# Slab-contiguous weights, value slabs gated by token tiles, state stores on ScalarE, four shift copies per group

## The diff under test

The host lays every weight out so that a slab is one contiguous block, with one contiguous row of 16 KB or more for each partition, in place of rows of 1 KB (2 KB for `w_out`) with a stride. The four value slabs, issued at once before, now each wait for a token tile to have landed (tiles 0, 2, 4 and 6), and token tiles 4 to 8 no longer wait for slabs. The store of the new sample state moves from SyncE's queue to ScalarE's. Four shift copies per group, each writing 128 partitions, take the place of 16 that write 32 each; the channel order of the convolution constants follows. The cost model's figures for DMA change, a small ScalarE operation is put in at the start, and one VectorE copy (`indb`) moves later.

```diff
-                dur = o.nb / (250e3 if qn == "pool" else 325e3)
+                dur = o.nb / 400e3
                 both = max(0.0, server[other] - t0)
-                if qn == "pool":
-                    dur = dur / 0.16 if dur / 0.16 <= both else dur + both * 0.84
+                sh = 0.72 if qn == "pool" else 0.28
+                dur = dur / sh if dur / sh <= both else dur + both * (1.0 - sh)
...
-    w_in = dt("w_in", [D, 6144], F32, kind="ExternalInput").ap()
+    w_in = dt("w_in", [24, 128, 4096], F32, kind="ExternalInput").ap()
...
-            return op(eng, fn, rd, wr, cost=(1.1 if eng == "pool" else 0.08), key=key, nb=nb, ndma=1, prio=prio,
+            return op(eng, fn, rd, wr, cost=(1.1 if eng == "pool" else 0.4), key=key, nb=nb, ndma=1, prio=prio,
...
+        op("act", lambda e: e.activation(out=rs16.f[:, 0:1], in_=vcol(V_GMIX), func=AF.Square), [vec.r], [rs16.r], cost=.2)
+        op("act", lambda e: e.activation(out=rs16.f[:, 0:1], in_=rs16.f[:, 0:1], func=AF.Ln, bias=EPS),
+           [rs16.r], [rs16.r], cost=.2, aset=2)
...
-            dma("sp", x.f[0:n, :], xall[row:row + n, :], wr=[x.r], key=kx, nb=n * 8192,
-                after=after)
+            xop.append(dma("sp", x.f[0:n, :], xall[row:row + n, :], wr=[x.r], key=kx, nb=n * 8192))
...
-            wbop.append(dma("pool", w3(wb[i], 256), w_in_v[:, :, c0:c0 + 256], wr=[wb[i].r], key="wb%d" % i,
-                            nb=2.1e6))
+            dma("pool", wb[i].b, w_in[c0 // 256], wr=[wb[i].r], key="wb%d" % i, nb=2.1e6, after=after)
...
-        vslab = [stream_wb(2048 + i * 256) for i in range(4)]
-        gate = [None, None, None, None, 0, 0, 1, 1, 1]
         for ti, (t0, n) in enumerate(ptiles):
-            prep(ti, t0, n, xTp3, xTp.s(ti), t0, False, 2094 if ti == 8 else None,
-                 () if gate[ti] is None else [wbop[gate[ti]]])
-            if ti == 6:
-                dma("sp", cst.f[:, 128:NCST], cst_d[:, 128:NCST], wr=[cst.s("rest")], key="cst", nb=425e3)
...
+            prep(ti, t0, n, xTp3, xTp.s(ti), t0, False, 2094 if ti == 8 else None)
+        dma("sp", cst.f[:, 128:NCST], cst_d[:, 128:NCST], wr=[cst.s("rest")], key="cst", nb=425e3)
+        vslab = [stream_wb(2048 + i * 256, [xop[2 * i]]) for i in range(4)]
...
-                dma("sp", shn_d[s0:s0 + 8, h].rearrange("s k v -> k s v"), S03, rd=[S0.r],
+                dma("act", shn_d[s0:s0 + 8, h].rearrange("s k v -> k s v"), S03, rd=[S0.r],
...
-                for r in range(4):
-                    for q in range(4):
-                        e.dma_start(out=US3[32 * r:32 * r + 32, q, :],
-                                    in_=u.b[32 * q:32 * q + 32, r:r + 1052]).then_inc(sem, 16)
-            op("sp", shifts, [u.r], [US.r], cost=3.0, key="us%d" % (g % 2), nb=.6e6, ndma=16)
+                for q in range(4):
+                    v = u.b[32 * q:32 * q + 32, 0:1052]
+                    src = bass.AP(v.tensor, v.offset, [v.ap[0], (1, 4), (1, 1052)])
+                    e.dma_start(out=US3[:, q, :], in_=src).then_inc(sem, 16)
+            op("sp", shifts, [u.r], [US.r], cost=2.0, key="us%d" % (g % 2), nb=1.1e6, ndma=4)
...
-            dma("pool", w3(w, 256), w_down_v[:, :, cb * 256:(cb + 1) * 256], wr=[w.r], key="wE%d" % (cb % 2), nb=5.8e6)
+            dma("pool", w.b, w_down[cb], wr=[w.r], key="wE%d" % (cb % 2), nb=5.8e6)
```

More of the change, by code:

```diff
@@ L301, in build_nc @@
     wrep_d = dt("wrep", [120, 1024], F32, kind="ExternalInput").ap()
-    w_in = dt("w_in", [D, 6144], F32, kind="ExternalInput").ap()
[L303 to L306, removed]
+    w_in = dt("w_in", [24, 128, 4096], F32, kind="ExternalInput").ap()
+    w_out = dt("w_out", [4, 128, 8192], F32, kind="ExternalInput").ap()
+    w_gate = dt("w_gate", [NFF // 2, 128, 4096], F32, kind="ExternalInput").ap()
+    w_up = dt("w_up", [NFF // 2, 128, 4096], F32, kind="ExternalInput").ap()
+    w_down = dt("w_down", [8, 128, NFF * 256], F32, kind="ExternalInput").ap()
     y_d = dt("y", [1024, D], F32, kind="ExternalOutput").ap()
@@ L313, in build_nc @@
     hscr = dt("hscr", [1024, D], F32).ap()
[L315 to L319, removed]
     with ExitStack() as es:
@@ L470, in transpose16, with prep @@
                    [vec.r], [dreg], px=[b], cost=.16 + 8 * n / 900.0)
-        def prep(i, row, n, dst3, dreg, t0, on_act, extra=None, after=()):
+        def prep(i, row, n, dst3, dreg, t0, on_act, extra=None):
             x = xinp[i % 5] if i < 9 else xin[i % 3]
@@ L493, in build_nc, with stream_wb @@
         wbi = [0]
-        wbop = []
-        def stream_wb(c0):
+        xop = []
+        def stream_wb(c0, after=()):
             i = wbi[0] % 4
             wbi[0] += 1
-            wbop.append(dma("pool", w3(wb[i], 256), w_in_v[:, :, c0:c0 + 256], wr=[wb[i].r], key="wb%d" % i,
-                            nb=2.1e6))
+            dma("pool", wb[i].b, w_in[c0 // 256], wr=[wb[i].r], key="wb%d" % i, nb=2.1e6, after=after)
             return wb[i], w3(wb[i], 256)
-        vslab = [stream_wb(2048 + i * 256) for i in range(4)]
-        gate = [None, None, None, None, 0, 0, 1, 1, 1]
         for ti, (t0, n) in enumerate(ptiles):
-            prep(ti, t0, n, xTp3, xTp.s(ti), t0, False, 2094 if ti == 8 else None,
-                 () if gate[ti] is None else [wbop[gate[ti]]])
-            if ti == 6:
-                dma("sp", cst.f[:, 128:NCST], cst_d[:, 128:NCST], wr=[cst.s("rest")], key="cst", nb=425e3)
-        op("dve", lambda e: e.tensor_copy(out=indb.b, in_=cst.f[:, C_IND:C_IND + 64]), [cst.s("rest")], [indb.r],
-           cost=.2)
+            prep(ti, t0, n, xTp3, xTp.s(ti), t0, False, 2094 if ti == 8 else None)
+        dma("sp", cst.f[:, 128:NCST], cst_d[:, 128:NCST], wr=[cst.s("rest")], key="cst", nb=425e3)
+        vslab = [stream_wb(2048 + i * 256, [xop[2 * i]]) for i in range(4)]
         for si in range(4):
@@ L1035, in load_wo @@
         def load_wo(i):
-            dma("pool", w3(wo[i], 512), w_out_v[:, :, i * 512:(i + 1) * 512], wr=[wo[i].r], key="wo%d" % i, nb=4.2e6)
+            dma("pool", wo[i].b, w_out[i], wr=[wo[i].r], key="wo%d" % i, nb=4.2e6)
         def sample_hist():
+            op("dve", lambda e: e.tensor_copy(out=indb.b, in_=cst.f[:, C_IND:C_IND + 64]), [cst.s("rest")], [indb.r],
+               cost=.2)
             dma("sp", wrp.f[0:120, :], wrep_d, wr=[wrp.r], key="wrep", nb=490e3)
@@ L1168, in stream_D @@
             wDi[0] += 1
-            dma("pool", w3(wD[i], 256), view[:, :, c0:c0 + 256], wr=[wD[i].r], key="wD%d" % i, nb=2.1e6)
+            dma("pool", wD[i].b, view[c0 // 256], wr=[wD[i].r], key="wD%d" % i, nb=2.1e6)
             return wD[i], w3(wD[i], 256)
@@ L1278, in build_nc @@
         for fp in range(NFF // 2):
-            wg, wgv = stream_D(w_gate_v, fp * 256)
-            wu, wuv = stream_D(w_up_v, fp * 256)
+            wg, wgv = stream_D(w_gate, fp * 256)
+            wu, wuv = stream_D(w_up, fp * 256)
             if fp == 0:
@@ L1437, in _consts @@
     cst[:, C_IDC:C_IDC + 128] = eye - np.float32(1.0 / 128)
-    cst[:, C_M32:C_M32 + 32] = 0.5 * np.tile(eye[0:32, 0:32], (4, 1))
+    cst[:, C_M32:C_M32 + 32] = 0.5 * np.repeat(eye[0:32, 0:32], 4, axis=0)
     return cst
@@ L1471 @@
     cwp = np.concatenate([cw, np.zeros((1, 1024), f32)], axis=0)
-    vecT[:, V_WT:V_WT + 256] = cwp.reshape(8, 4, 8, 4, 32).transpose(1, 4, 2, 3, 0).reshape(128, 256)
+    vecT[:, V_WT:V_WT + 256] = cwp.reshape(8, 4, 8, 4, 32).transpose(4, 1, 2, 3, 0).reshape(128, 256)
     vecT[:, V_W30:V_W30 + 8] = chunks(cw[30])
@@ L1476, with slabs @@
     wrep = np.ascontiguousarray(np.tile(cw[0:30], (4, 1)))
-    w_in0 = np.ascontiguousarray(np.asarray(w_in, f32)[0])
-    w_out0 = np.ascontiguousarray(np.asarray(w_out, f32)[0])
-    w_g0 = np.ascontiguousarray(np.asarray(w_ffn_gate, f32)[0])
-    w_u0 = np.ascontiguousarray(np.asarray(w_ffn_up, f32)[0])
-    w_d0 = np.ascontiguousarray(np.asarray(w_ffn_down, f32)[0])
+    def slabs(w, n):
+        w = np.asarray(w, f32)[0]
+        k, m = w.shape[0] // 128, w.shape[1] // n
+        return np.ascontiguousarray(w.reshape(k, 128, m, n).transpose(2, 1, 0, 3).reshape(m, 128, k * n))
+    w_in0 = slabs(w_in, 256)
+    w_out0 = slabs(w_out, 512)
+    w_g0 = slabs(w_ffn_gate, 256)
+    w_u0 = slabs(w_ffn_up, 256)
+    w_d0 = slabs(w_ffn_down, 256)
     in_maps = []
```

## The program it belongs to

```python
z = _rmsnorm(h, g_mix) @ w_in                     # 2048 -> 6144
q, f, i, og, ga, gb = jnp.split(z, ...)           # 1024 columns each
# group A: gated linear recurrence, 8 heads, key and value dim 128
fgate = lb + (1.0 - lb) * jax.nn.sigmoid(f)
# S_t = diag(f_t) S_{t-1} + k_t v_t^T,  o_t = S_t^T q_t   (k = 1 - fgate, v = i)
o_a = rmsnorm_per_head(o) * hgrn_g * jax.nn.silu(og)
# group B: u = ga * sigmoid(gb); causal depthwise convolution of width 31; group norm; silu
h = h + concat([o_a, o_b]) @ w_out
h = h + (silu(hf @ w_gate) * (hf @ w_up)) @ w_down   # hf = _rmsnorm(h), 2048 -> 5632 -> 2048
# outputs: final RMSNorm of h, new recurrent states, new convolution states
```

## Where the time went without the edit

| what | value |
|---|---|
| time, median of 3 runs | 1762.83 us (lowest 1761.07) |
| the profiled execution: time, span of its slowest core | 1762.6 us, 1760.9 us |
| TensorE matmul busy | 1670.9 us, 95% of the span |
| ScalarE, VectorE, GpSimd busy | 518.5, 513.5, 153.5 us |
| chain of work that ended last | PE 88%, DMA 4%, DVE 2%, ACT 2%, issue 1%, SPq 1% |
| DMA of weights (GpSimd's queue) | 210304 packets, 111.15 MB written, 52.1% of the DMA engines' span |
| DMA of SyncE's queue | 57309 packets, 82.41 MB, 15.2% |

### Profiler output for the unedited kernel

One profiled execution on the slowest core, in us unless ns is written; L12 is line 12 of the kernel. 1 busy time (PEld: TensorE's weight loads), 2 busy tenths in 40 slices (PEclk: granted clock), 3 DMA queues, 4 the chain that ended last, 5 costly groups with the idle time before them and its releaser, 6 DMA issues.

```text
span 1760.9 us, 33110 instructions; the slowest of 8 cores (1748.1 to 1760.9 us)
## 1 busy us (share of the span) xinstructions
PE 1670.9 (95%) x13836; PEld 1186.3 (67%) x13836; DVE 513.5 (29%) x940; ACT 518.5 (29%) x977; POOL 153.5 (9%) x112
## 2 busy tenths in 40 slices
PE   2699999998998979999999999999999999999998
PEld 2587676676664544456666666666666689999997
DVE  3408826567563443432111111111111100000015
ACT  3527537676664765111010010010100101101012
POOL 1000210112222000001010100101010000000000
PEclk9899999999999999989999999999999999999999
DMA  9866556676879934329756659585766466666665
GB/s 217 195 102 133 92 73 96 124 120 124 158 152 194 236 78 112 138 99 137 97 64 81 73 72 132 59 94 60 85 70 75 48 111 94 91 90 91 91 115 195
DMA packets 268048, 196.72 MB, mean 112 GB/s; under 512 B 5211, under 2 KB 256603, under 8 KB 263567
## 3 DMA queue, kind: packets, MB, share of 16 engines
q0 software_dynamic: 210304, 111.15, 52.1%
q1 hardware_dynamic: 57309, 82.41, 15.2%
q10 hardware_dynamic: 288, 1.05, 0.1%
HBM read 271.11 MB, written 27.91 MB: 170 GB/s over the span
## 4 chain that ended last, share of the span: by engine, by line
PE 88%; DMA 4%; DVE 2%; ACT 2%; issue 1%; SPq 1%; POOL 0%; ACTq 0%; DVEq 0%; POOLq 0%
PE PS L634 50%; PE PS L1319 17%; PE PS L1179 6%; PE PS L522 3%; PE PS L554 3%; DMA arena<-w_in 2%; PE PS L717 2%; PE PS L1004 1%; SPq L978 1%; PE PS L1341 1%; PE PS L463 1%; DMA arena<-xall 1%; DMA arena<-arena 1%; PE PS L878 0%; PE PS L1204 0%
## 5 line engine op out<-in xcount | busy, mean ns | idle before, releaser
L634 PE MATMUL PS<-arena 128*128 128x344 bf16 (+4 forms) x6144 | 923.6, 311 | 10.8 <-DVE arena L961 10.0
L634 PEld LDWEIGHTS PS<-arena 128*128 128x128 bf16 x6144 | 596.9, 98 | 317.2 <-issue 13.7
L1319 PE MATMUL PS<-arena 128*128 128x256 bf16 x2816 | 309.0, 273 | 0.0
L1319 PEld LDWEIGHTS PS<-arena 128*128 128x128 bf16 x2816 | 274.9, 98 | 31.8
L1275 DVE TENSOR_TENSOR arena<-PS,arena 128x352 bf16<-128x352 f32 (+1 forms) x132 | 68.6, 520 | 544.5 <-PE PS L634 539.2
L1273 ACT ACTIVATE arena<-PS 128x352 f32<-128x352 f32 (+1 forms) x132 | 60.7, 460 | 554.4 <-PE PS L634 554.4
L1179 PE MATMUL PS<-arena 128*128 128x512 bf16 x512 | 115.0, 384 | 2.0 <-ACT arena L1029 1.7
L1328 ACT ACTIVATE arena<-arena 128x256 bf16<-128x256 f32 x64 | 26.7, 417 | 287.6 <-DVE arena L1326 287.6
L1326 DVE TENSOR_TENSOR arena<-PS,arena 128x256 f32<-128x256 f32 x64 | 27.2, 425 | 257.0 <-PE PS L1319 249.4
L1179 PEld LDWEIGHTS PS<-arena 128*128 128x128 bf16 x512 | 50.3, 99 | 62.5 <-issue 5.8
L345 POOL DMA_DIRECT2D arena<-w_gate x22 | 25.1, 1143 | 707.4 <-PE PS L634 492.8
(11 more groups left out here) (155 smaller groups left out, 1124.8 us busy)
## 6 DMA issues: line engine op xcount, KB each, us to landing
arena<-w_in POOLq DMA_DIRECT2D x32, 1024.0 KB, 12.3
arena<-xall SPq DMA_DIRECT2D x24, 1024.0 KB, 9.8
arena<-w_gate POOLq DMA_DIRECT2D x22, 1024.0 KB, 14.0
arena<-w_up POOLq DMA_DIRECT2D x22, 1024.0 KB, 16.9
arena<-w_down POOLq DMA_DIRECT2D x8, 2816.0 KB, 25.7
arena<-arena SPq DMA_DIRECT2D x128, 65.8 KB, 5.3
arena<-sh SPq DMA_DIRECT2D x16, 512.0 KB, 4.5
shn<-arena SPq DMA_DIRECT2D x16, 512.0 KB, 5.4
```

Of the source, the lines that this page charges most:

```text
L634: ins = e.matmul(ps(b)[:, 0:n], wv[:, k, m * 128:(m + 1) * 128], src3[:, k, c0:c0 + n], start=(k == 0), stop=(k == 15))
L1319: ins = e.matmul(ps(b)[:, 0:256], hm3[:, k, ti * 128:ti * 128 + 128], wv[:, k, :], start=(k == 0), stop=(k == NFF - 1))
```

## Timing with the edit

Change in run time: +0.73%.

The changed kernel takes 1775.1 us where the kernel before took 1761.1 and 1762.8 us; on the same chip the ratio is 1.0073, with a 95% interval of 1.0044 to 1.0102. The forecast was 1722 us.

The account below looks back on a forecast made before the run. The prediction took TensorE to bound the kernel, with gains only where it idles: 27 us at the start, 12 us at shift copies, 4 us of clock, less 3 us for stores, 40 us saved, so 1722 us, range 1695 to 1746.

Parts of the forecast that it names:

- help only the start; later slabs already come in time: Weight loads: contiguous slabs were to pay only at the start, since later slabs already arrive in time; no separate size.
- 12 us and 4 us of clock forecast: Shift copies: four issues instead of 16 save 6 us twice, and TensorE without these gaps keeps its clock, 4 us more.
- The prediction's reserve: Shift copies: the same bytes landing in larger copies may take 2 us longer.
- 27 us forecast: Start: earlier tile 0 and slab 0 let the value stage end sooner than 125.4 us, 27 us saved.
- near 103 us: Start: end of value matmuls and transposes with some starving of TensorE; near 95 us if it never starves.
- the 42.3 us row of that chain: Start, kernel before: the prediction read it as the chain's wait of 42.3 us for the first value slab.
- 3 us forecast: State stores: 16 issues by ScalarE keep it busy 10 us, of which 3 us reach the end as a loss.

## Afterwards

### Why the prediction was wrong

**The main cause of the outcome.** The prediction said that contiguous slabs "help only the start; later slabs already come in time". The later slabs did come in time; what it left out is what their packets do to other transfers. The shift copies (SyncE's on-chip copies, for which TensorE's convolution matmuls wait) share the DMA engines with the loads of `w_out`, whose packets grew from 1024 to 16384 written bytes. With nothing but those four loads put back into 1024-byte packets, out of nearly the same contiguous block, the changed kernel took 1751.5 us (0.42% faster than before, where it was 0.73% slower), its convolution stretch fell from 147.5 to 127.0 us, and a shift copy landed in 9.2 us in place of 27.4. The layout alone, put into the kernel before, made it 2.25% slower. This is the failed step that turned a small gain into a loss, worth about 20 us. The start fell short of its term by about as much (below).

The Trainium skill, "DMA: Bandwidth & Descriptors", section "Queues, rings and completion order", says that a DMA engine takes turns between its queues and drains a whole packet of one before it goes to the next. The trace agrees in direction: at nearly equal bytes (4.91 and 4.47 MB) and share (83.1% and 83.5%) of the weights' queue the landing grew from 9.2 to 27.4 us with the length of its packets. The page counts several descriptors to a packet; whether the packets of the trace are that unit, no run here shows. The Trainium skill, "Perfetto Trace Analysis", section 'What "DMA-bound" means', advises large descriptors for a DMA-bound kernel. By its busy TensorE (95% of the span) this kernel was not one: the share of the weights' queue did fall, from 52.1% to 35.4%, and the time did not, since TensorE waited for the landing of single copies.

**The shift copies (12 us and 4 us of clock forecast).** The forecast was that four issues in place of 16 shorten TensorE's wait, and that its clock holds up without the gap. Apart from the long packets this was right, and nearly in size. With the packets short, four copies and all else of the change leave the convolution stretch 12.6 us shorter than before (127.0 against 139.6); going back to 16 copies in the changed kernel, long packets and all, made that stretch 8.6 us longer. The prediction's reserve, "2 us longer" for larger copies to land, was 30.5 us against 6.1 us because of the weights beside them. The clock went with the gap: between 549 and 583 us it was 0.66 in the changed kernel, 0.85 in the kernel before and 0.95 with the short packets.

**The start (27 us forecast, 6.8 us measured).** The forecast had the first slab at 20 us, then 64 us of value matmuls and 10 us of transposes, to "end near 95 us if TensorE never starves", or near 103 us. On core 7 the first slab landed at 26.7 us, and the stage ended at 116.7 us: between 26.9 and 68.7 us TensorE did only 144 of the 576 value matmuls, 16 us of work, and the transposes. The step that failed is the overlap of the other 432, 48.0 us, with the loads. In the fixed order of instructions they stand behind the last token tile, as before the change, and that tile landed only 7.6 us earlier (60.9 against 68.5 us). That the block was that large was to be read from the chain of the kernel before. The prediction also took the 42.3 us row of that chain for the wait for the first slab. It ends at 45.2 us, when the second slab landed, on which token tiles 6 to 8 waited; the first had landed at 31.1 us. A visible 15.8 us stall of VectorE on a load of constants was not worth its length: with it removed the start measured 116.3 against 116.5 us, since the last tile landed only 0.3 to 2.2 us sooner.

**The order of instructions (no term in the sum).** The new cost figures cost about 7 us around the first matmuls of the output projection, where ScalarE now switches function tables for every half of a convolution group, at 1.28 us a load, and TensorE idles 7.0 us in place of 2.0. With the old figures alone put back the output projection and FFN take 754.7 us as in the kernel before (761.9 with the new ones), and the whole changed kernel took 0.35% less than the kernel before, although the long wait for the shift copies stayed. So in sum about 20 us from long packets and some 10 us from the order (7.2 us there, 2.7 us at the start) stand against 12.6 us gained in the convolution and 9.5 us at the start. Whether both mended together add up was not run.

**ScalarE's store issues (3 us forecast).** No cost shows: the projections, where the stores are issued, take 403.1 us against 402.1 us, within the spread between cores, and 401.3 us with the stores on ScalarE and the old figures. They were not isolated. The 1.9 us of the down-projection stretch are not explained.

### What to carry to other kernels

Before making a background transfer's packets longer, list the short, latency-bound transfers that run beside it, and look at the time from issue to landing of those, not at the share of busy DMA or at packet counts. A bulk load that already comes in time gained nothing here from long packets; where it overlaps a copy that the critical engine waits for, keep its packets short (1024 bytes written was the only shorter length run here), or put it in a stretch without such copies. When an early stage is said to overlap loads, read from the order of instructions how much work stands behind the last load, and after changing a scheduler's cost figures compare the orders, table loads on ScalarE first.

### What the hardware showed that was not expected

- At nearly equal bytes (4.91 and 4.47 MB in 34 us) and equal busy share (83%) of the weights' queue, weight packets of 16384 bytes (about 1.4 us each) in place of 1024 bytes (about 0.1 us) made 263 KB copies on another queue land in 27.4 us in place of 9.2 us.
- An issue of a 66 KB copy, normally 0.57 us, took 12.8 and 15.4 us on SyncE when the kernel before got the long weight packets: the delay there also showed as issue time, and through a buffer as a wait on VectorE (45.5 us), whose own operation then took 0.54 us.
- GpSimd's issue of a weight load fell with the contiguous rows from a mean of 1143 ns to 528 ns (`w_gate`). GpSimd was not on the path, and nothing came of it.
